# The MLP's matmuls in another order, and wide matmuls that stream short runs of columns of the high and low half in turn

## The chip, the cores and the metric

One core of one Trainium2 chip runs the whole program. The metric is the device time of one execution in microseconds (us). Before the change it is 2932.01 us, the median of two runs (2931.5 and 2932.52 us). The profile below is of one other execution of the same program.

## What is computed

Two transformer-like blocks, one after the other, on a sequence of 256 tokens with 2048 channels, all in float32. The change touches the MLP at the end of the first block:

```python
h = rms_norm(x, norm_mlp_g[l]) @ w_mlp_up[l]        # 2048 -> 8192
x = x + jnp.square(jax.nn.relu(h)) @ w_mlp_down[l]  # 8192 -> 2048
```

The rest (four branches with a recurrence, pooling, a short convolution and attention, gates, a second block with two attentions, a convolutional feed-forward and a gated embedding) is untouched.

## The kernel before, in words

**Product in three terms.** Each float32 weight and each float32 activation is held as a high part (`wh`, and columns 0 to 255 of an activation tile) and a low part (`wl`, and columns 256 to 511 of the same tile). A product is high x high + high x low + low x high. The activation tile `x` is [128, 512]: 256 tokens of the high half, then 256 tokens of the low half, 1024 bytes further on. A **wide** matmul (line 699) has the high weights as its stationary operand and streams all 512 columns of `x`; the two halves land in two halves of one PSUM row `ps[:, g, t, :]`. A **narrow** matmul (line 704) has the low weights and streams the 256 high columns; it adds to the first half of the same row. At the end of a unit ScalarE copies the second half out (line 1100, `bcopy`), and VectorE adds the two halves (line 1722, `summ`).

**Pieces.** Weights come in pieces of 512 rows by 256 columns: one DMA of 512 KB into a ring of four `raw` slots, a ScalarE cast to `w_high` (line 1085), a VectorE subtraction to `w_low` (line 1652). A piece is four k tiles (k = 0 to 3) by two output tiles (t = 0, 1), so it takes 8 wide and 8 narrow matmuls, each with its own load of 128 x 128 weights. PE waits once ahead of a piece for `split_done`, which says that both parts of all its weights are there, and its last matmul increments `w_used`, which lets ScalarE cast into the slot again. So the order within a piece changes neither wait.

**Phases.** A list of phases (`plan()`) orders the work: each has a number of units (two output tiles each) and pieces per unit. The MLP is `mlp_up0, mlp_down0, mlp_up1, mlp_down1, ... mlp_down3`: eight phases of 8 units x 4 pieces = 32 pieces, hence 256 wide and 256 narrow matmuls in each. In the MLP a piece's order is, for each k, wide, narrow (t = 0), wide, narrow (t = 1). In all other phases it is wide, wide, narrow, narrow. Folded phases (`mix_*` among them) issue no wide matmul: they stream the high half (line 694) and the low half (line 696) of `x` as two narrow ones with the same weights, into the same 256 columns.

Other matmuls between phases matter here only once: the float32 matmuls of lines 747 and 748 (sums of squares over partitions), each of which shows as two passes over its 256 columns.

Of the kernel before, what the change touches and what calls it, by code (L numbers as in the profile page):

```python
# [24 lines left out]
P = 128  # L25
S = 256
# [63 lines left out]
class Phase:  # L90
# [19 lines left out]
    "squared": {"resid": [1, 1], "mix": [1, 1], "accsq": [1, 1, 1, 1]},  # L110
    "sq_added": {"resid": [1, 1], "mix": [1, 1], "accsq": [1, 1, 1, 1]},
}


def folded(ph, j):

    return ph.kind.startswith("branch") or ph.kind == "ple" or last_direct(ph, j)
# [116 lines left out]
def build(nc, A, out):  # L234
# [5 lines left out]
    with ExitStack() as ctx:  # L240
# [8 lines left out]
        wh = sb("w_high", [P, RING, 4 * S], F32R)  # L249
        wl = sb("w_low", [P, RING, 4 * S], F32R)  # L250
# [15 lines left out]
        ps = ctx.enter_context(nc.psum_tensor("ps_gemm", [P, 2, 2, 2 * S], F32))  # L266
# [398 lines left out]
        def _(pe):  # L665
            pe.sem_inc(w_used, RING)

            def high(t):
                return t[:, 0:S]

            def piece(ph, x_in, need, i, j, s, need_tile=None):

                n, g, at = unit_no(ph, i, j), bank(ph, j), slot(ph, j, s)
                if s == 0:
                    pe.wait_ge(summed, n + 1)
                if need:
                    need(i, j, s)
                halved = ph.name == "proj_0" and s < 2
                if halved:
                    pe.wait_ge(half_low, 2 * s + j + 1)  # L680
                else:
                    pe.wait_ge(split_done, piece_no(ph, i, j, s) + 1 + RING)
                for k in range(4):
                    if halved and k == 2:
                        pe.wait_ge(split_done, 2 * s + j + 1 + RING)
                    if need_tile:
                        need_tile(s, j, k)
                    x = x_in(i, j, 4 * s + k)
                    first = s == 0 and k == 0
                    final = s == ph.ppu - 1 and k == 3  # L690
                    def high_product(t):
                        o = k * S + t * P
                        if folded(ph, j):
                            nc.tensor.matmul(ps[:, g, t, 0:S], wh[:, at, o:o + P], high(x),  # L694
                                             start=first, stop=False, skip_group_check=True)
                            nc.tensor.matmul(ps[:, g, t, 0:S], wh[:, at, o:o + P], x[:, S:2 * S],  # L696
                                             start=False, stop=False, skip_group_check=True)
                        else:
                            nc.tensor.matmul(ps[:, g, t, :], wh[:, at, o:o + P], x,  # L699
                                             start=first, stop=False, skip_group_check=True)  # L700

                    def low_product(t):
                        o = k * S + t * P
                        return nc.tensor.matmul(ps[:, g, t, 0:S], wl[:, at, o:o + P], high(x),  # L704
                                                start=False, stop=final, skip_group_check=True)
                    if not ph.name.startswith("mlp_"):
                        high_product(0)
                        high_product(1)
                        low_product(0)
                        last = low_product(1)  # L710
                    else:
                        for t in range(2):
                            high_product(t)
                            last = low_product(t)
                last.then_inc(w_used, 1)

            def units(ph, x_in, need=None, once=None, need_tile=None, at=(0, 3)):
# [34 lines left out]
            for _ in range(3):  # L752
                last = nc.tensor.matmul(pm[:, 3, :], sqacc[:, 0, 0:P], sqacc[:].rearrange("p o n -> p (o n)"),
                                        start=True, stop=True)
# [59 lines left out]
            for c in range(4):  # L814
                last = nc.tensor.matmul(pm[:, 3, 0:S], ones, G[:, 16 + c, :], start=(c == 0), stop=(c == 3))
# [5 lines left out]
            for k in range(KT):  # L821
                c = 8 * HEADS * (k // 4) + HEADS * (k % 4)
                nc.tensor.matmul(pm[0:5 * HEADS, 0, 0:S], wf_s[:, c:c + 5 * HEADS], act_a[:, k, 0:S], start=(k == 0),
                                 stop=(k == KT - 1), skip_group_check=True)
                last = nc.tensor.matmul(pm[0:HEADS, 0, 0:S], wf_s[:, c:c + HEADS], act_a[:, k, S:2 * S], start=False,
                                        stop=(k == KT - 1), skip_group_check=True)
# [6 lines left out]
            for c in range(BT):  # L833
                take(fill, 3)
                pe.wait_ge(lru_u, 3 * (c + 1))
                if c:
# [3 lines left out]
                                 stop=True).then_inc(lru_ps, 1)  # L840
                pe.wait_ge(pooled, c + 1)
                if c:
                    pe.wait_ge(pool_y, c)
                nc.tensor.matmul(pm[:, 2, 0:S], pool_w[:, c, :], tile(G, 25), start=True,
                                 stop=True).then_inc(pool_ps, 1)
                if c == 0:

                    pe.wait_ge(cum_ready, 1)
                    for q in range(2):
                        last = nc.tensor.transpose(pm[:, 0, 256 + 8 * q:264 + 8 * q],  # L850
                                                   PJ[0:HEADS, 32, q * P:q * P + P], ident[0:HEADS, 0:HEADS])
# [3 lines left out]
            for c in range(BT):  # L855
                take(fill, 2)
                pe.wait_ge(at_sq, c + 1)
                if c:
                    pe.wait_ge(y_high, 12 + c)
                nc.tensor.matmul(pm[:, 0, :], same_head, G[:, 16:18, :].rearrange("p o n -> p (o n)"),  # L860
                                 start=True, stop=True).then_inc(at_ssq, 1)
# [5 lines left out]
                for q in range(2):  # L867
                    last = nc.tensor.transpose(pm[:, 1, q * P:q * P + P], PJ[:, 28 + c, q * P:q * P + P], ident)
# [10 lines left out]
                for e in range(2):  # L879
                    nc.tensor.matmul(pm[:, 2 + e, 0:P], G[heads[e], 20, 0:P], G[heads[e], 21, 0:P], start=True,  # L880
                                     stop=True)
                for e in range(2):
                    last = nc.tensor.matmul(pm[:, 2 + e, P:3 * P], G[heads[e], 20, P:S], G[heads[e], 21, :],
                                            start=True, stop=True)
# [1693 lines left out]
```

## Time and profile before

| | us |
|---|---|
| median of the two timed runs | 2932.01 |
| profiled execution, first to last instruction (span) | 2929.8 |
| PE busy | 2918.4 |
| weight loads (PEld) busy | 2570.8 |
| VectorE busy | 1920.8 |
| ScalarE busy | 1510.8 |
| DMA queue of the weights | 59.6% of 16 engines' span |

PE is busy for the span's whole length; its clock in the records is the full one nearly throughout. Matmuls are pipelined, so the duration of one overlaps the next one's: what a matmul costs is the distance from its start to the start of the next, and a phase's cost is read from a window as long as the phase. The eight MLP phases lie between 753.46 and 1464.53 us of the span.

### The profile page before, as it was taken

The page shows a single profiled execution, that of the slowest core. Times are in us where ns is not written, and L with a number is a line of the kernel's source. Part 1 is how long each engine was busy: PE and PEld are TensorE (multiplying, and loading weights), DVE is VectorE, ACT ScalarE, POOL GpSimd, SP SyncE. Part 2 cuts the span into 40 slices and gives each one's busy share as a digit, 9 for nine tenths or more (in the row PEclk, how much of TensorE's full clock was granted, in tenths as well). Part 3 has the DMA queues.
Part 4 walks back from the last instruction along what each step waited for, and adds up shares of the span by engine and source line. Part 5 has one row for each costly group of instructions (what it writes and reads, how often), then busy time and mean ns, then how long its engine had stood idle before and what let it go on. Part 6 is the DMA issues. An engine that isn't in the chain of part 4 may idle for free. (4 is left out here: it accounts for less than half of the span.)

```text
span 2929.8 us, 48840 instructions
## 1 busy us (share of the span) xinstructions
PE 2918.4 (100%) x17292; PEld 2570.8 (88%) x17292; DVE 1920.8 (66%) x2209; ACT 1510.8 (52%) x1896; POOL 226.9 (8%) x191
## 2 busy tenths in 40 slices
PE   9999999999999999999999999999999999999999
PEld 7888898998888888888888888988888888888888
DVE  6696765566665656656656566655787567757775
ACT  5576644455544444444544446555665455545564
POOL 1010020102101010000200000001000000010021
PEclk9999999999999999999999999999999999999999
DMA  8666667666565666656565555556565666666555
GB/s 248 165 186 180 173 183 229 184 177 191 194 192 182 195 191 187 193 181 197 180 197 180 167 161 168 185 185 208 159 201 180 199 187 187 192 187 187 186 158 173
DMA packets 543861, 545.94 MB, mean 186 GB/s; under 512 B 17304, under 2 KB 542112, under 8 KB 543744
## 3 DMA queue, kind: packets, MB, share of 16 engines
q1 hardware_dynamic: 540576, 536.79, 59.6%
q0 software_dynamic: 2480, 7.10, 0.9%
q8 instruction: 68, 1.11, 0.2%
q10 hardware_dynamic: 688, 0.53, 0.1%
q14 instruction: 49, 0.40, 0.0%
HBM read 542.25 MB, written 2.11 MB: 186 GB/s over the span
## 5 line engine op out<-in xcount | busy, mean ns | idle before, releaser
L1652 DVE TENSOR_TENSOR w_low<-raw,w_high 128x1024 fp32r<-128x1024 f32 x1012 | 1260.2, 1258 | 780.4 <-ACT w_high L1085 775.5
L1085 ACT CAST w_high<-raw 128x1024 fp32r<-128x1024 f32 x1012 | 1049.6, 1048 | 994.1 <-PE ps_gemm L704 968.9
L699 PE MATMUL ps_gemm<-act_a,w_high 128*128 128x512 f32 x4448 | 1433.5, 395 | 3.9 <-DVE act_a L2196 1.8
L699 PE MATMUL ps_gemm<-act_b,w_high 128*128 128x512 f32 x3208 | 1044.3, 395 | 0.0
L704 PEld LDWEIGHTS ps_gemm<-act_a,w_low 128*128 128x128 f32 x4608 | 861.7, 188 | 152.0
L704 PE MATMUL ps_gemm<-act_a,w_low 128*128 128x256 f32 x4608 | 991.7, 278 | 0.0
L704 PE MATMUL ps_gemm<-act_b,w_low 128*128 128x256 f32 x3520 | 778.8, 279 | 0.0
L699 PEld LDWEIGHTS ps_gemm<-act_a,w_high 128*128 128x128 f32 x4448 | 713.0, 188 | 50.4 <-issue 5.7
L704 PEld LDWEIGHTS ps_gemm<-act_b,w_low 128*128 128x128 f32 x3520 | 652.5, 189 | 96.9
L699 PEld LDWEIGHTS ps_gemm<-act_b,w_high 128*128 128x128 f32 x3208 | 524.4, 188 | 42.4
L1722 DVE TENSOR_TENSOR summ<-ps_gemm,bcopy 128x512 f32<-128x512 f32 x220 | 150.6, 685 | 8.8 <-ACT bcopy L1100 8.8
L1100 ACT COPY bcopy<-ps_gemm 128x512 f32<-128x512 f32 x241 | 139.7, 580 | 27.4 <-PE ps_gemm L704 27.4
L2412 POOL TENSOR_TENSOR proj<-proj,summ 128x512 f32 x32 | 41.4, 1293 | 991.4 <-DVE summ L1722 991.4
L1803 DVE SCALAR_TENSOR_TENSOR gates<-summ,params,gates 128x254 f32<-128x254 f32 (+1 forms) x176 | 77.3, 481 | 16.0 <-ACT gates L1182 9.4
L2398 POOL TENSOR_TENSOR proj<-proj,summ 128x512 f32 x32 | 59.1, 1848 | 357.8 <-DVE summ L1786 357.5
L1733 DVE TENSOR_TENSOR summ<-summ,rstd 128x512 f32<-128x512 f32 x120 | 83.1, 692 | 4.2
L694 PE MATMUL ps_gemm<-act_b,w_high 128*128 128x256 f32 x312 | 81.7, 283 | 0.2 <-DVE summ L1786 0.2
L696 PE MATMUL ps_gemm<-act_b,w_high 128*128 128x256 f32 x312 | 81.6, 283 | 0.0
L1140 ACT CAST act_a<-summ 128x512 f32 (+1 forms) x32 | 19.9, 622 | 97.2 <-DVE summ L1746 97.2
L1127 ACT ACTIVATE gates<-summ 128x512 f32<-128x512 f32 (+1 forms) x40 | 25.3, 632 | 69.9 <-DVE summ L1733 69.9
L694 PEld LDWEIGHTS ps_gemm<-act_b,w_high 128*128 128x128 f32 x312 | 59.9, 192 | 0.4 <-issue 0.4
L696 PEld LDWEIGHTS ps_gemm<-act_b,w_high 128*128 128x128 f32 x312 | 59.9, 192 | 0.0
(291 smaller groups left out, 1204.5 us busy)
## 6 DMA issues: line engine op xcount, KB each, us to landing
raw<-in_w_in SPq DMA_DIRECT2D x348, 512.0 KB, 4.2
raw<-in_w_up SPq DMA_DIRECT2D x176, 512.0 KB, 3.5
raw<-in_w_mlp_up SPq DMA_DIRECT2D x128, 512.0 KB, 4.0
raw<-in_w_mlp_down SPq DMA_DIRECT2D x128, 512.0 KB, 3.5
raw<-in_w_down SPq DMA_DIRECT2D x88, 512.0 KB, 3.6
raw<-in_w_out SPq DMA_DIRECT2D x64, 512.0 KB, 4.7
raw<-in_w_branch SPq DMA_DIRECT2D x32, 512.0 KB, 4.0
raw<-in_w_ple_gate SPq DMA_DIRECT2D x32, 512.0 KB, 3.5
```

What stands on the lines that cost most here:

```text
L694: nc.tensor.matmul(ps[:, g, t, 0:S], wh[:, at, o:o + P], high(x), start=first, stop=False, skip_group_check=True)
L696: nc.tensor.matmul(ps[:, g, t, 0:S], wh[:, at, o:o + P], x[:, S:2 * S], start=False, stop=False, skip_group_check=True)
L699: nc.tensor.matmul(ps[:, g, t, :], wh[:, at, o:o + P], x, start=first, stop=False, skip_group_check=True)
L704: return nc.tensor.matmul(ps[:, g, t, 0:S], wl[:, at, o:o + P], high(x), start=False, stop=final, skip_group_check=True)
L1085: nc.scalar.copy(wh[:, at, :], raw[:, at, :]).then_inc(high_ready, 1)
L1100: nc.scalar.copy(bcopy[:, g], ps[:, g, :, S:2 * S]).then_inc(b_copied, 1)
L1652: nc.vector.tensor_tensor(wl[:, at, :], raw[:, at, :], wh[:, at, :].bitcast(F32), ALU.subtract).then_inc(split_done, 1)
L1722: nc.vector.tensor_tensor(s2, A_half, bcopy[:, g], ALU.add).then_inc(summed, 1)
L1733: nc.vector.tensor_tensor(s2, s2, r2, ALU.mult).then_inc(scaled, 1)
L1803: last = nc.vector.scalar_tensor_tensor(out=y[:, t, sh:S], in0=summ[:, g, t, 0:S - sh], scalar=pcol("conv_w2", c0 + t + 88 * tap), in1=y[: ...
L2398: nc.gpsimd.tensor_tensor(d, d, s2, ALU.add).then_inc(merged if split else epi_done, 1)
L2412: nc.gpsimd.tensor_tensor(d, d, s2, ALU.add).then_inc(epi_done, 1)
```

## The change

Three tables by phase name now choose the order and the form of the matmuls in `piece` (PE's part). The number of matmuls, the weights they load, the columns they stream and the cells of PSUM that they add to are the same; no DMA, cast, subtraction, wait or semaphore is added, removed or moved past another.

- `K_TILES_TOGETHER`: in `mlp_up0` a piece's 8 wide matmuls come first, then its 8 narrow ones; in `mlp_down0` 4 wide, 4 narrow, twice.
- `COLUMN_RUN`: in `mlp_up1` (4), `mlp_up2` (2), `mlp_up3` (16) and `mlp_down1` (64) a wide matmul streams that many columns of the high half, then as many of the low half, then the next ones of the high half, and so on. Source and destination have the same order of columns, so each column lands where it did. These four phases also go from wide, narrow, wide, narrow to wide, wide, narrow, narrow.
- `PAIRED`: `mlp_down2` and `mlp_down3` keep wide, narrow, wide, narrow. All phases outside the MLP keep their order.

```diff
+K_TILES_TOGETHER = {"mlp_up0": 4, "mlp_down0": 2}
+COLUMN_RUN = {"mlp_up1": 4, "mlp_up2": 2, "mlp_up3": 16, "mlp_down1": 64}
+PAIRED = ("mlp_down2", "mlp_down3")
...
-                for k in range(4):
-                    if halved and k == 2:
+                def high_product(k, t, run=None):
+                    o, x = k * S + t * P, x_in(i, j, 4 * s + k)
+                    first = s == 0 and k == 0
+                    if folded(ph, j):
...
+                    elif run:
+                        o3 = ps[:, g, t, :].rearrange("p (e c r) -> p c e r", e=2, r=run)
+                        nc.tensor.matmul(o3, wh[:, at, o:o + P], x.rearrange("p (e c r) -> p c e r", e=2, r=run),
+                                         start=first, stop=False, skip_group_check=True)
+                    else:
+                        nc.tensor.matmul(ps[:, g, t, :], wh[:, at, o:o + P], x,
+                                         start=first, stop=False, skip_group_check=True)
...
+                together = K_TILES_TOGETHER.get(ph.name, 1)
+                for k0 in range(0, 4, together):
+                    if halved and k0 == 2:
                         pe.wait_ge(split_done, 2 * s + j + 1 + RING)
                     if need_tile:
-                        need_tile(s, j, k)
...
-                    if not ph.name.startswith("mlp_"):
-                        high_product(0)
-                        high_product(1)
-                        low_product(0)
-                        last = low_product(1)
-                    else:
+                        need_tile(s, j, k0)
+                    if ph.name in PAIRED:
                         for t in range(2):
-                            high_product(t)
-                            last = low_product(t)
+                            high_product(k0, t)
+                            last = low_product(k0, t)
+                        continue
+                    for k in range(k0, k0 + together):
+                        for t in range(2):
+                            high_product(k, t, COLUMN_RUN.get(ph.name))
+                    for k in range(k0, k0 + together):
+                        for t in range(2):
+                            last = low_product(k, t)
                 last.then_inc(w_used, 1)
```

## Rows read from the trace of the kernel before

**Rows 1.** The page: busy time by engine, PE and its clock over forty slices.

```profile
PE 2918.4 (100%) x17292; PEld 2570.8 (88%) x17292; DVE 1920.8 (66%) x2209; ACT 1510.8 (52%) x1896; POOL 226.9 (8%) x191
...
PE   9999999999999999999999999999999999999999
...
PEclk9999999999999999999999999999999999999999
```

**Rows 2.** Who waited for whom within the MLP, us in total, times, longest.

```profile
ACT w_high L1085 <- PE ps_gemm L704: 264.7, 176, 1.8
DVE w_low L1652 <- ACT w_high L1085: 208.2, 179, 1.5
```

**Rows 3.** Windows by phase: gates_a2, w_out, the eight MLP phases, then all MLP.

```profile
core 0: us, PE busy (x) PEld busy (x) DVE busy (x) ACT busy (x) POOL busy (x), PEclk, DMA share, GB/s
439.86:529.03 89.17, 89.17 (x514) 77.80 (x513) 50.76 (x49) 40.57 (x46) 3.56 (x3) 1.00 0.74 221
664.29:753.46 89.17, 89.17 (x514) 77.80 (x513) 59.70 (x58) 46.11 (x61) 21.79 (x17) 1.00 0.59 189
753.46:843.30 89.84, 89.84 (x519) 79.04 (x517) 60.77 (x65) 43.35 (x52) 3.21 (x3) 1.00 0.60 192
843.30:932.05 88.75, 88.75 (x515) 78.25 (x514) 49.69 (x43) 37.95 (x41) 9.05 (x7) 1.00 0.61 193
932.05:1020.79 88.74, 88.74 (x514) 78.24 (x513) 58.34 (x61) 40.46 (x47) 1.29 (x1) 1.00 0.59 186
1020.79:1109.54 88.75, 88.75 (x515) 78.25 (x513) 49.70 (x43) 37.95 (x41) 9.05 (x7) 1.00 0.61 193
...
1375.78:1464.53 88.75, 88.75 (x515) 78.25 (x514) 57.00 (x57) 46.49 (x62) 19.35 (x14) 1.00 0.58 184
...
753.46:1464.53 711.07, 711.07 (x4103) 626.79 (x4102) 441.84 (x434) 325.06 (x378) 53.60 (x41) 1.00 0.60 189
```

**Rows 4.** Timeline of PE in mlp_up1: start, length, line (wide L699, narrow L704).

```profile
949.73 0.39 PE L699 MATMUL ps_gemm<-act_b,w_high 128*128 128x512 f32 x1
949.96 0.28 PE L704 MATMUL ps_gemm<-act_b,w_low 128*128 128x256 f32 x1
950.07 0.39 PE L699 MATMUL ps_gemm<-act_b,w_high 128*128 128x512 f32 x1
950.30 0.28 PE L704 MATMUL ps_gemm<-act_b,w_low 128*128 128x256 f32 x1
```

**Rows 5.** Window of mix_a2, a folded phase: 192 narrow matmuls, none wide.

```profile
529.03:552.07 23.04, 23.04 (x194) 23.04 (x193) 14.06 (x16) 9.40 (x10) 9.12 (x5) 1.00 0.56 149
```

**Rows 6.** Groups by line: the two kinds of matmul, and VectorE's and ScalarE's operations of 512 columns.

```profile
L699 PE MATMUL ps_gemm<-act_a,w_high 128*128 128x512 f32 x4448 | 1433.5, 395 | 3.9 <-DVE act_a L2196 1.8 <-DVE act_a L2192 1.1 <-DVE act_a L1883 1.1
...
L704 PE MATMUL ps_gemm<-act_a,w_low 128*128 128x256 f32 x4608 | 991.7, 278 | 0.0
...
L1722 DVE TENSOR_TENSOR summ<-ps_gemm,bcopy 128x512 f32<-128x512 f32 x220 | 150.6, 685 | 8.8 <-ACT bcopy L1100 8.8
L1733 DVE TENSOR_TENSOR summ<-summ,rstd 128x512 f32<-128x512 f32 x120 | 83.1, 692 | 4.2
...
L1100 ACT COPY bcopy<-ps_gemm 128x512 f32<-128x512 f32 x241 | 139.7, 580 | 27.4 <-PE ps_gemm L704 27.4
```

**Rows 7.** Timeline of PE at the float32 matmuls in mlp_up0, two passes of 256 columns each.

```profile
764.78 0.59 PE L747 MATMUL ps_small<-sqacc,common 128*128 128x256 f32 x2
765.21 0.59 PE L748 MATMUL ps_small<-sqacc,common 128*128 128x256 f32 x2
765.45 0.59 PE L699 MATMUL ps_gemm<-act_b,w_high 128*128 128x512 f32 x1
```

More of the change, by code:

```diff
@@ L682, in piece @@
                     pe.wait_ge(split_done, piece_no(ph, i, j, s) + 1 + RING)
-                for k in range(4):
-                    if halved and k == 2:
+                def high_product(k, t, run=None):
+                    o, x = k * S + t * P, x_in(i, j, 4 * s + k)
+                    first = s == 0 and k == 0
+                    if folded(ph, j):
+                        nc.tensor.matmul(ps[:, g, t, 0:S], wh[:, at, o:o + P], high(x),
+                                         start=first, stop=False, skip_group_check=True)
+                        nc.tensor.matmul(ps[:, g, t, 0:S], wh[:, at, o:o + P], x[:, S:2 * S],
+                                         start=False, stop=False, skip_group_check=True)
+                    elif run:
[4 more added lines that the diff above has]
+                        nc.tensor.matmul(ps[:, g, t, :], wh[:, at, o:o + P], x,
+                                         start=first, stop=False, skip_group_check=True)
@@ new lines, in low_product @@
+                def low_product(k, t):
+                    o, x = k * S + t * P, x_in(i, j, 4 * s + k)
+                    final = s == ph.ppu - 1 and k == 3
+                    return nc.tensor.matmul(ps[:, g, t, 0:S], wl[:, at, o:o + P], high(x),
+                                            start=False, stop=final, skip_group_check=True)
+                together = K_TILES_TOGETHER.get(ph.name, 1)
+                for k0 in range(0, 4, together):
+                    if halved and k0 == 2:
@@ L685, in piece @@
                         pe.wait_ge(split_done, 2 * s + j + 1 + RING)
                     if need_tile:
-                        need_tile(s, j, k)
[L688 to L697, printed above, removed]
-                        else:
-                            nc.tensor.matmul(ps[:, g, t, :], wh[:, at, o:o + P], x,
-                                             start=first, stop=False, skip_group_check=True)
@@ L702, in low_product @@
[L702 to L705, printed above, removed]
-                    if not ph.name.startswith("mlp_"):
-                        high_product(0)
-                        high_product(1)
-                        low_product(0)
-                        last = low_product(1)
-                    else:
-                        for t in range(2):
-                            high_product(t)
-                            last = low_product(t)
+                        need_tile(s, j, k0)
```

## The prediction, made before the run

> **What bounds the kernel.** I read the page first: PE is busy for 100% of the span, in every one of the forty slices, and at its full clock in all of them [rows 1]. VectorE stands at 66%, ScalarE at 52%. A page like this says only that PE is the engine; whether it is limited by its own stream or by waits that the records hide has to come from a stage. So I read the waits inside the MLP next: PE waits for nobody there. The long rows are ScalarE's cast waiting for PE to finish a slot (264.7 us in all) and VectorE's subtraction waiting for that cast (208.2 us) [rows 2]. Both engines have time over in every piece, and the slots come free at PE's pace. Therefore what PE needs for its matmuls is what the program takes, one for one, in both directions; a slower PE only gives the others more slack, and a PE faster by a fraction of a microsecond per piece would still find the weights ready.
>
> Then I took a window for each phase, since the mean of a matmul row is a latency and not a cost. Seven of the eight MLP phases take 88.74 or 88.75 us, whether they are up or down phases [rows 3] (four of the seven stand there). For 32 pieces that is 2.773 us per piece, or 347 ns for a pair of one wide and one narrow matmul. The timeline splits the pair: the wide one holds PE for 230 ns, the narrow one for about 117 ns [rows 4]. The difference of 113 ns for 256 more columns makes 0.44 ns a column. Hence 512 columns need at most 226 ns of pure streaming: the stream itself fills the pair nearly wholly, and there is little for any order to win.
>
> **The change part by part.**
>
> *What doesn't move.* The matmuls are as many as before, 16 to a piece, with 16 weight loads. The wait ahead of a piece covers both weight parts, so no narrow matmul can be early and no wide one waits for something new; the increment of `w_used` stays on a piece's last matmul. DMA, ScalarE, VectorE and GpSimd issue the same in the same order. Only PE's time per piece can change, in six of the eight phases.
>
> *Order, four phases.* `mlp_up1`, `mlp_up2`, `mlp_up3` and `mlp_down1` go from alternating (WNWN) to WWNN. The trace has this order already: `gates_a2` and `w_out`, of 32 pieces as well, take 89.17 us against 88.75 [rows 3]. That is 0.42 us more for a phase, 13 ns a piece. DMA load differs between those two (share 0.74 and 0.59) and the time doesn't, so it is the order. Four phases: 4 x 0.42 = 1.7 us.
>
> *Order, two phases.* `mlp_up0` gets 8 wide then 8 narrow, `mlp_down0` 4 and 4 twice. No phase of the trace runs so many of one kind, so I bound it. From below: as few changes of kind as that could cost nothing, the 88.75 us of an alternating phase. From above: in `mix_a2` narrow matmuls follow each other all the way, 23.04 us for 192, so 120 ns each [rows 5], 3 ns more than the 117 ns of an alternating one; with 8 narrow ones a piece that adds 27 ns, and with the 13 ns of WWNN on top 40 ns, or 1.3 us a phase. The nearest row is WWNN, which is the same thing with runs of two, so I take 0.42 us for each: 0.8 us. The `mlp_up0` window holds 1.1 us more than the others, for two float32 matmuls; they stay.
>
> *Runs of columns, four phases.* 4 x 256 = 1024 wide matmuls now read and write in a broken order. The trace shows no matmul that does this: each one streams a single contiguous stretch of 128, 256 or 512 columns. This is the term that can be large.
>
> From below: nothing. The same columns are read and written by the same number of steps; what is known to be free elsewhere is a jump between two long runs. VectorE's sum of halves reads PSUM as two runs of 256 columns with 1 KB between and takes 685 ns, against 692 ns for a contiguous operation of the same size, and ScalarE's copy reads two such runs too [rows 6]. A gain would have to come out of the 230 - 213 ns by which a wide matmul exceeds 512 columns at 2.4 GHz, the clock's level that is granted here. That is at most 17 ns, 17 us over 1024; no row shows any order of columns that wins it, but I can't exclude some.
>
> From above: PE has a slower rate in this trace. The float32 matmuls take 430 ns for two passes over 256 columns, 215 ns a pass [rows 7], where a narrow matmul has 117. A wide matmul streamed at that half rate would take 430 ns instead of 230, so 200 ns more, 51.2 us for each phase of 256 and 205 us for all four.
>
> Between these lie prices per jump. Runs of 2, 4, 16 and 64 make 256, 128, 32 and 8 runs of columns in a wide matmul, 424 over the four phases, times 256 matmuls = 108,544 run starts. At one column's time (0.44 ns) each, that is 48 us; at two, 96 us.
>
> I take nothing. The shortest run is still two neighbouring 4-byte words, starting at an even word in both memories, and the order of the columns is fixed and known ahead, without a dependence between one and the next: no row shows PE paying for an address, only for columns. It is the choice that I am least sure of, for the nearest rows are of runs a hundred times longer.
>
> The Trainium skill speaks on both sides in one place. "Advanced Engine Details and Errata", section Memory Cachelines, says of PSUM that any access pattern that isn't contiguous slows matmuls down significantly, and adds right after it that every two consecutive elements should be contiguous for best throughput. By the first sentence all four phases pay, the case of 205 us below if the slowdown is the half rate; by the second, runs of two are enough and the cost is nothing. No row of this trace tells them apart. "Vector Engine (DVE) Microarchitecture Reference", section The SBUF access granule: adjacent pairs, measured for VectorE that hops between runs of at least two words on an 8-byte boundary are free; for PE no row here shows it.
>
> **The sum.** 1.7 + 0.8 + 0 = 2.5 us. The span of the profiled execution is 2929.8 us, 2.2 us under the median of the runs; the difference lies outside the span and stays. New span 2932.3, new time 2932.01 + 2.5 = 2934.5 us, +0.1%. It is far within the 2% that a measurement of this kernel can tell from no change.
>
> **The rivals.**
>
> *A price per run (slower or about level).* Each start of a run costs PE a fixed time, since a new line is opened in one of the memories. It would fall mostly on `mlp_up2` and half as much on `mlp_up1`. For it: a long sequence of short runs is something that PE does nowhere in this trace. Against: the sum of halves on VectorE. At one column's time 2934.5 + 48 = 2982 us; at two 3030 us, slower by 3.3%. It decides at 58.6 us (2%), that is at 0.52 ns a run.
>
> *Only runs of two at half rate.* If a run must fill more than two words to feed PE at its full rate (the float32 passes show that it can be fed at half), `mlp_up2` alone goes to about 140 us: 2934.5 + 51 = 2986 us. Runs of four are then free.
>
> *Any broken order at half rate.* All four phases at about 140 us: 2934.5 + 205 = 3139 us, slower by 7%. This is the side opposite to my forecast, and one mechanism: it doesn't ask how long a run is. Against it: halves with a jump between are free for the other two engines [rows 6].
>
> *A small gain.* The streaming of both halves in turn, or long series of one kind, takes away part of what a matmul holds PE beyond its columns. With half of the 17 ns: 2934.5 - 8.7 = 2926 us. For it speaks only that this surplus exists.
>
> *The new order costs nothing.* If the 13 ns of WWNN belong to something else of those phases, the time is 2932.0. I count it with the forecast.
>
> **How the numbers follow.** Forecast 0.68 (2932 to 2937, its own range); small gain 0.06; price per run about one column 0.07; runs of two alone at half rate 0.07; price of two columns 0.06; any broken order 0.05; the rest 0.01. The predicted time is the forecast's, 2934.5. The range starts at 2926, the gain's, and goes to 2983, above the case of one column per run: 0.68 + 0.06 + 0.07 = 0.81. Faster by over 2% has no mechanism: all that the eight phases spend beyond columns at 2.4 GHz is (88.75 - 81.9) x 8 = 55 us; 0.01. Slower takes the two high cases and a bit of the spread of the others, 0.12. The rest, 0.87, is within 2%.
>
> **What would show it.** In windows by phase: `mlp_down2` and `mlp_down3` at 88.75 us as before; `mlp_up1`, `mlp_up2`, `mlp_up3`, `mlp_down1` at 89.17 all alike; `mlp_up0` at 90.3 and `mlp_down0` at 89.2. If the four differ from each other in the order 2, 4, 16, 64, there is a price per run, and its size is the difference of `mlp_up2` and `mlp_up1` over 256 x 128 run starts. If `mlp_up2` alone stands out, it is the pair. The forecast falls if any phase is longer by more than 1.5 us, or if PE waits for `w_low` inside the MLP, which now it doesn't.

## The result, and the profile after

The changed kernel takes 2970.63 us (median of two runs, 2969.86 to 2971.4) against 2932.01 us: a ratio of 1.0131, 95% interval 1.0114 to 1.0147. It is slower by 38.6 us, inside the stated range and on the forecast's side, but 36 us from the forecast's 2934.5 and with a mechanism that the forecast had at nothing. The profiled execution's span grew from 2929.8 to 2967.7 us.

The page after, in the parts that answer to [rows 1]:

```profile
PE 2956.2 (100%) x17292; PEld 2575.3 (87%) x17292; DVE 1922.5 (65%) x2209; ACT 1511.9 (51%) x1896; POOL 224.9 (8%) x191
...
PEclk9999999999999999999999999999999999999999
```

The same 17292 matmuls, the same clock, 37.8 us more of PE. Who waited for whom in the MLP, as in [rows 2]:

```profile
ACT w_high L1097 <- PE ps_gemm L707: 299.3, 182, 2.5
DVE w_low L1664 <- ACT w_high L1097: 246.1, 186, 2.4
```

PE still waits for nobody there; the others wait longer for it. So the loss is in the matmuls themselves. The windows of the eight MLP phases, in their order, with the columns of [rows 3]:

```profile
753.68:843.93 90.25, 90.25 (x517) 79.42 (x517) 60.71 (x64) 43.32 (x52) 3.20 (x3) 1.00 0.61 191
843.93:933.74 89.81, 89.81 (x513) 78.48 (x513) 49.41 (x43) 37.96 (x41) 9.03 (x7) 1.00 0.62 191
933.74:1027.61 93.87, 93.87 (x513) 78.85 (x513) 58.25 (x61) 41.13 (x47) 1.29 (x1) 1.00 0.56 176
1027.61:1116.78 89.17, 89.17 (x513) 77.80 (x513) 49.55 (x43) 37.93 (x41) 9.02 (x7) 1.00 0.62 191
1116.78:1232.01 115.23, 115.23 (x513) 81.12 (x513) 58.44 (x61) 41.23 (x47) 1.28 (x1) 1.00 0.48 146
1232.01:1320.76 88.75, 88.75 (x513) 78.25 (x513) 49.67 (x43) 37.94 (x41) 9.06 (x7) 1.00 0.60 189
1320.76:1412.07 91.31, 91.31 (x513) 78.84 (x513) 58.25 (x61) 40.40 (x47) 1.29 (x1) 1.00 0.60 181
1412.07:1502.53 90.46, 90.46 (x513) 78.48 (x513) 57.07 (x57) 46.45 (x62) 19.32 (x14) 1.00 0.57 182
```

The windows add up to 748.85 us against 711.07, so this table has the whole loss. One phase stands out, `mlp_up2` with runs of two: 115.23 - 88.75 = 26.5 us. Then `mlp_up1` (runs of 4) 5.1, `mlp_up3` (16) 2.6, `mlp_down0` 1.1, `mlp_up0` and `mlp_down1` 0.4 each. And `mlp_down3`, whose code didn't change, takes 90.46 us instead of 88.75, while `mlp_down2`, of the same code, does not: 1.7 us that no step of the prediction has. The sum is 37.8 us. The timeline of PE in `mlp_up2` (line 698 is the wide matmul with runs, line 707 the narrow one; two records are merged where it says x2):

```profile
1200.34 0.82 PE L698 MATMUL ps_gemm<-act_b,w_high 128*128 128x512 f32 x2
1200.99 0.41 PE L707 MATMUL ps_gemm<-act_b,w_low 128*128 128x256 f32 x2
1201.24 0.82 PE L698 MATMUL ps_gemm<-act_b,w_high 128*128 128x512 f32 x2
```

Two wide matmuls in runs of two hold PE for 0.65 us, 325 ns each, where [rows 4] have 230. Neither the forecast's 230 nor the half rate's 430.

### The profile page after: what moved, and what is told of

Read it like the earlier page. It is cut to its first block and busy times, and to the rows that moved or that the text cites. A ratio compares the mean times of both kernels' runs of the same rounds, so it can differ in the third digit from the quotient of the medians.

```text
span 2967.7 us, 48840 instructions
## 1 busy us (share of the span) xinstructions
PE 2956.2 (100%) x17292; PEld 2575.3 (87%) x17292; DVE 1922.5 (65%) x2209; ACT 1511.9 (51%) x1896; POOL 224.9 (8%) x191
## 5 line engine op out<-in xcount | busy, mean ns | idle before, releaser
L701 PE MATMUL ps_gemm<-act_a,w_high 128*128 128x512 f32 x4192 | 1327.5, 396 | 4.0 <-DVE act_a L2208 1.8
L707 PEld LDWEIGHTS ps_gemm<-act_a,w_low 128*128 128x128 f32 x4608 | 852.3, 188 | 168.9
L707 PE MATMUL ps_gemm<-act_a,w_low 128*128 128x256 f32 x4608 | 939.6, 278 | 0.0
L707 PEld LDWEIGHTS ps_gemm<-act_b,w_low 128*128 128x128 f32 x3520 | 640.9, 189 | 161.0 <-issue 0.2
L701 PE MATMUL ps_gemm<-act_b,w_high 128*128 128x512 f32 x2440 | 753.0, 396 | 0.0
L701 PEld LDWEIGHTS ps_gemm<-act_a,w_high 128*128 128x128 f32 x4192 | 661.3, 188 | 36.8 <-issue 5.5
L707 PE MATMUL ps_gemm<-act_b,w_low 128*128 128x256 f32 x3520 | 682.2, 280 | 0.0
L701 PEld LDWEIGHTS ps_gemm<-act_b,w_high 128*128 128x128 f32 x2440 | 379.0, 189 | 8.6
L698 PE MATMUL ps_gemm<-act_b,w_high 128*128 128x512 f32 x768 | 271.8, 437 | 0.0
L698 PEld LDWEIGHTS ps_gemm<-act_b,w_high 128*128 128x128 f32 x768 | 118.9, 189 | 0.0
L698 PE MATMUL ps_gemm<-act_a,w_high 128*128 128x512 f32 x256 | 80.4, 395 | 0.0
```

The lines of the kernel that those rows point to most:

```text
L698: nc.tensor.matmul(o3, wh[:, at, o:o + P], x.rearrange("p (e c r) -> p c e r", e=2, r=run), start=first, stop=False, skip_group_check=True)
L701: nc.tensor.matmul(ps[:, g, t, :], wh[:, at, o:o + P], x, start=first, stop=False, skip_group_check=True)
```

## The experiments

Since every phase has its own window, one kernel tries eight forms at once. All windows below have the columns of [rows 3], and each is of one execution. "Plain" means wide matmuls of one contiguous stretch; WWNN and WNWN are the two orders (wide, wide, narrow, narrow and wide, narrow, wide, narrow). A plain phase in WWNN takes 89.17 us, as `gates_a2` and `w_out` do in [rows 3]; a surplus below is over that unless another base is named. The same form in two WWNN kernels agreed within 0.5 us, but for fours (93.87 and 95.57 us) and for pairs with a jump of 256 bytes (162.98 and 164.14 us).

**Order alone.**

```diff
-COLUMN_RUN = {"mlp_up1": 4, "mlp_up2": 2, "mlp_up3": 16, "mlp_down1": 64}
+COLUMN_RUN = {}
```

> The changed kernel without its runs of columns: the order stays (8 wide then 8 narrow in mlp_up0, 4 and 4 in mlp_down0, two and two in mlp_up1, mlp_down1, mlp_up2, mlp_up3, alternating in mlp_down2 and mlp_down3), each wide matmul streams its 512 columns in one stretch. Theory 1 (the time is in the runs of columns, the order costs little): mlp_up2 falls from 115.23 to 89.17 us, mlp_up1 from 93.87 to 89.17, mlp_up3 from 91.31 to 89.17; in all 2932 + 0.4 + 1.1 + 4 x 0.42 = 2935 us. Theory 2 (the order costs much and the runs only add to it): over 2945 us. On mlp_down3, whose code did not change and which takes 90.46 us against 88.75: if the runs of the phase ahead of it are the cause it is back at 88.75 here; if it is the order of that phase it stays at 90.46.

2939.15 us against 2933.26 for the kernel before on the same chip, ratio 1.0021 (1.0011 to 1.003). `mlp_up2`, then `mlp_down2`, `mlp_up3`, `mlp_down3`:

```profile
1112.40:1201.57 89.17, 89.17 (x515) 77.80 (x514) 58.31 (x61) 40.43 (x47) 1.29 (x1) 1.00 0.60 184
1201.57:1292.03 90.46, 90.46 (x515) 78.47 (x514) 49.31 (x43) 37.92 (x41) 9.04 (x7) 1.00 0.61 190
1292.03:1381.21 89.18, 89.18 (x515) 77.80 (x514) 58.30 (x61) 40.43 (x47) 1.29 (x1) 1.00 0.59 184
1381.21:1471.66 90.45, 90.45 (x515) 78.40 (x514) 57.05 (x57) 46.45 (x62) 19.28 (x14) 1.00 0.57 182
```

The runs of columns make up all but 5.9 us of the loss, as theory 1 has it, and the four WWNN phases are at 89.17 to 89.19 as predicted. But 5.9 is more than the 3.2 us (0.4 + 1.1 + 4 x 0.42) that theory 1 adds up: now both alternating phases take 90.45 us, `mlp_down2` too, without any run of columns near. The runs of columns are not needed for the 1.7 us.

**Runs alone**, in the order of before.

```diff
+K_TILES_TOGETHER = {}
+COLUMN_RUN = {'mlp_up1': ('both', 2, 4), 'mlp_up2': ('both', 2, 2), 'mlp_up3': ('both', 2, 16), 'mlp_down1': ('both', 2, 64)}
+PAIRED = ('mlp_up0', 'mlp_down0', 'mlp_up1', 'mlp_down1', 'mlp_up2', 'mlp_down2', 'mlp_up3', 'mlp_down3')
...
-                            high_product(k0, t)
+                            high_product(k0, t, COLUMN_RUN.get(ph.name))
```

> The kernel before (alternating order in all of the MLP), with the runs of 4, 2, 16 and 64 columns in mlp_up1, mlp_up2, mlp_up3 and mlp_down1 alone. Theory 1 (a price of its own for short runs, whatever stands around the wide matmul): mlp_up2 is 26 us over 88.75, so near 114.8 us, mlp_up1 4.7 us over (93.4), mlp_up3 2.1 us over (90.9), mlp_down1 level; 2965 us in all. Theory 2 (the price arises because two wide matmuls with short runs follow each other): most of it goes, mlp_up2 under 102 us.

(In this and the next kernels an entry of `COLUMN_RUN` says which side is broken, into how many blocks the 512 columns are split, and the run length.)

2974.49 us against 2933.26, ratio 1.0142 (1.0125 to 1.0159), and in `mlp_up2`:

```profile
1114.92:1234.32 119.40, 119.40 (x514) 80.48 (x513) 58.38 (x61) 41.14 (x47) 1.28 (x1) 1.00 0.46 141
```

Theory 2 falls: two wide ones in a row aren't needed. Theory 1 has the side right and the sizes wrong, and its total of 2965 us is 9.5 us short. In this order the pairs cost 30.7 us over 88.75 instead of 26.1 over 89.17, fours 3.5 (92.24 us) and sixteens 3.4 (92.16), and `mlp_down1` with runs of 64 and the unchanged `mlp_down3` came out at 90.44 and 90.45. The order WWNN costs more where wide matmuls are plain, but saves 4.2 us (115.23 against 119.40) where runs of two stand.

**The length of the run.** WWNN in all MLP phases; plain, then runs of 128, 64, 32, 16, 8, 4 and 2.

```diff
+COLUMN_RUN = {'mlp_down0': ('both', 2, 128), 'mlp_up1': ('both', 2, 64), 'mlp_down1': ('both', 2, 32), 'mlp_up2': ('both', 2, 16), 'mlp_down2': ('both', 2, 8), 'mlp_up3': ('both', 2, 4), 'mlp_down3': ('both', 2, 2)}
```

> All eight MLP phases in the order wide, wide, narrow, narrow; mlp_up0 with one stretch, then runs of 128, 64, 32, 16, 8, 4 and 2 columns in mlp_down0, mlp_up1, mlp_down1, mlp_up2, mlp_down2, mlp_up3 and mlp_down3. Theory 1 (a fixed price per start of a run): the surplus over 89.17 us halves with every doubling of the run, so from 26 us at 2 it would be 13, 6.5, 3.3, 1.6, 0.8 and 0.4 us. The changed kernel has 4.7 us at 4 and 2.1 at 16, which doesn't fit. Theory 2 (runs of two cannot be fed at the full rate, runs of four and more can; what is left there is a shift between the clocks of PE and its surroundings): 26 us at 2, then values of 0 to 5 us at 4 to 32 that don't go by halves, and 0 at 64 and 128.

The seven phases from runs of 128 to runs of 2:

```profile
843.73:932.91 89.18, 89.18 (x514) 77.81 (x513) 49.57 (x43) 37.94 (x42) 9.02 (x7) 1.00 0.61 191
932.91:1022.08 89.17, 89.17 (x514) 77.80 (x513) 58.32 (x61) 40.44 (x48) 1.29 (x1) 1.00 0.59 185
1022.08:1112.54 90.46, 90.46 (x514) 78.62 (x513) 49.22 (x43) 37.85 (x42) 8.99 (x7) 1.00 0.61 190
1112.54:1203.86 91.32, 91.32 (x514) 78.67 (x513) 58.21 (x61) 40.40 (x48) 1.28 (x1) 1.00 0.59 181
1203.86:1296.31 92.45, 92.45 (x514) 78.80 (x513) 48.78 (x43) 37.89 (x42) 9.00 (x7) 1.00 0.59 185
1296.31:1391.88 95.57, 95.57 (x513) 79.12 (x512) 58.17 (x61) 41.76 (x48) 1.29 (x1) 1.00 0.57 174
1391.88:1507.11 115.23, 115.23 (x514) 81.19 (x513) 57.66 (x57) 47.38 (x63) 19.12 (x14) 1.00 0.46 148
```

The surplus is 0, 0, 1.3, 2.1, 3.3, 6.4 and 26.1 us. Doubling the run does not halve it between 32 and 8, and from 4 to 2 it falls fourfold: not one price per start. Runs of two are a case of their own, as theory 2 has it, but its "0 to 5" is short of the 6.4 at four columns, and that value isn't fixed either: the same form took 93.87 us in the changed kernel, with another phase ahead of it.

**Which side pays.** WWNN; only the source (SBUF) or only the destination (PSUM) has the broken order.

```diff
+                        side, e, r = run
+                        broken, plain = "p (e c r) -> p c e r", "p (c e r) -> p c e r"
+                        o3 = ps[:, g, t, :].rearrange(plain if side == "src" else broken, e=e, r=r)
+                        x3 = x.rearrange(plain if side == "dst" else broken, e=e, r=r)
```

> Part of the computation is changed: in six phases either the source or the destination of a wide matmul alone has the broken order of columns, so that products land in other tokens' columns. Order wide, wide, narrow, narrow in all MLP phases. mlp_up0 plain; mlp_down0 source alone in runs of 2, mlp_up1 destination alone in runs of 2, mlp_down1 source alone in runs of 4, mlp_up2 destination alone in runs of 4, mlp_down2 both in runs of 2, mlp_up3 source alone in runs of 16, mlp_down3 destination alone in runs of 16. Theory 1 (reading the activations from SBUF in pairs is the slow side): mlp_down0 near 115 us, mlp_up1 at 89.2. Theory 2 (adding into PSUM in pairs is): mlp_up1 near 115, mlp_down0 at 89.2. Theory 3 (each side costs, and they add): both between. mlp_down2 is near 115 in any case.

Source in pairs, destination in pairs, source in fours, destination in fours, both in pairs:

```profile
843.30:958.52 115.22, 115.22 (x514) 81.13 (x514) 46.11 (x43) 38.10 (x41) 8.97 (x7) 1.00 0.48 150
958.52:1047.71 89.19, 89.19 (x514) 77.82 (x514) 58.31 (x61) 40.46 (x47) 1.29 (x1) 1.00 0.59 184
1047.71:1141.58 93.87, 93.87 (x514) 78.85 (x514) 48.57 (x43) 38.57 (x41) 9.06 (x7) 1.00 0.58 183
1141.58:1230.75 89.17, 89.17 (x514) 77.80 (x514) 58.31 (x61) 40.45 (x47) 1.29 (x1) 1.00 0.59 184
1230.75:1345.97 115.22, 115.22 (x514) 81.11 (x514) 46.10 (x43) 38.10 (x41) 8.97 (x7) 1.00 0.47 150
```

The clearest answer of the study. The source alone costs all that both cost, 26.05 us for pairs and 4.70 for fours, and the destination alone costs at most 0.02 us. Sixteens behave alike (91.31 and 89.19). Theory 1.

**How far the next run lies.** Runs of two, but from 2, 4, 8, 16, 32, 64 and 128 blocks of columns in turn (`e`), so that the jump shrinks.

```diff
+COLUMN_RUN = {'mlp_up0': ('both', 2, 2), 'mlp_down0': ('both', 4, 2), 'mlp_up1': ('both', 8, 2), 'mlp_down1': ('both', 16, 2), 'mlp_up2': ('both', 32, 2), 'mlp_down2': ('both', 64, 2), 'mlp_up3': ('both', 128, 2), 'mlp_down3': ('both', 64, 4)}
```

> Runs of two columns throughout, but the next run lies elsewhere: source and destination take the 512 columns as e blocks and stream two columns of each block in turn. Order wide, wide, narrow, narrow in all phases. The jump between one run and the next is 1024 bytes in mlp_up0 (e = 2, the change's form), then 512, 256, 128, 64, 32 and 16 bytes in mlp_down0, mlp_up1, mlp_down1, mlp_up2, mlp_down2 and mlp_up3; mlp_down3 has runs of four columns with jumps of 32 bytes. Theory 1 (each run of two takes a whole read of a 16-byte line and uses half of it; where the next line lies doesn't matter): all seven phases with runs of two are at 115.2 us (mlp_up0 at 116.1), mlp_down3 at 89 to 95 us. Theory 2 (two places 1 KB apart disturb each other, such as a bank hit twice): only the large jumps cost, and 16 to 64 bytes are at 89.2.

Both theories fail. Jumps of 1024, 512, 256, 128, 64, 32 and 16 bytes took 116.11, 160.20, 162.98, 143.36, 140.80, 148.49 and 149.33 us. The first, which is the change's form, is by far the cheapest; not only the number of runs counts, but also what is read next. The jump of 512 bytes and, last, the runs of four with a jump of 32 bytes:

```profile
869.41:1029.61 160.20, 160.20 (x514) 83.37 (x514) 46.35 (x43) 38.27 (x41) 9.09 (x7) 1.00 0.34 107
...
1774.57:1864.60 90.03, 90.03 (x514) 78.66 (x514) 57.01 (x57) 46.44 (x62) 19.19 (x14) 1.00 0.55 176
```

With a jump of 32 bytes, twos cost 59.3 us over 89.17 and fours 0.9: at this jump it is the half-used 16 bytes that are dear. The jump has a price of its own even so: pairs pay 26 to 75 us by where the next one lies, and fours, which use their 16 bytes whole, pay 4.7 to 6.4 us at 1 KB. Since these kernels broke both sides, PSUM could have a share, so the sides were parted again. Source alone at 512 bytes, destination alone at 512; the same at 32 and at 256; fours at 32 from the source alone:

> Part of the computation is changed: source or destination alone is broken, so products land in other tokens' columns. Order wide, wide, narrow, narrow. Runs of two with a jump of 512 bytes: mlp_down0 source alone, mlp_up1 destination alone; with a jump of 32 bytes: mlp_down1 source, mlp_up2 destination; with 256 bytes: mlp_down2 source, mlp_up3 destination; mlp_down3: runs of four with a jump of 32 bytes, source alone. With both sides broken these took 160.2, 148.5 and 163.0 us, and 90.0 for the runs of four. Theory 1 (all of the price is the reading, as for the jump of 1 KB, and a line that is visited again only later costs more than one visited again at once): the three source phases take 160, 148 and 163 us, the three destination phases 89.2. Theory 2 (the extra over 115 us is the adding into PSUM with short jumps): the source phases take 115 us each, and the destination phases hold the rest, 45, 33 and 48 us over 89.2.

```profile
844.03:1004.29 160.26, 160.26 (x514) 83.38 (x513) 46.36 (x43) 38.27 (x41) 9.09 (x7) 1.00 0.35 110
1004.29:1093.48 89.19, 89.19 (x514) 77.82 (x513) 58.30 (x61) 40.44 (x47) 1.29 (x1) 1.00 0.58 180
```

The other source phases took 148.91 (32 bytes) and 164.14 us (256), the other destination phases 89.17 and 89.18, and the fours 90.02. Theory 1: all of it is reading, at each of the distances parted (32, 256, 512 and 1024 bytes).

**Runs that end in the middle of 16 bytes.** 504 columns, destination contiguous; `shift` is the first column read.

```diff
+                        halves = x.rearrange("p (e n) -> p e n", e=2)[:, :, shift:shift + 252]
+                        x3 = halves.rearrange("p e (c r) -> p c e r", r=r)
```

> Part of the computation is changed: wide matmuls stream 504 columns, and in two cases from the wrong tokens, so the output is not the reference's. Destination contiguous, order wide, wide, narrow, narrow in all phases. mlp_up0 and mlp_down0: one stretch of 504 columns, starting at column 0 and at column 2. mlp_up1 and mlp_down1: runs of 4 of the high and low half in turn, starting at column 0 (each run fills one 16-byte line) and at column 2 (each run touches two lines). mlp_up2 and mlp_down2: runs of 12, starting at column 0 (three lines) and 2 (four lines). mlp_up3: runs of 2. mlp_down3: runs of 6. Theory 1 (the price is in the number of 16-byte lines that are read; 252 lines for 504 columns cannot be read at the full rate, 126 can): mlp_down1 is as slow as mlp_up3, near 114 us, while mlp_up1 is near 93; mlp_down2 is little over mlp_up2, and mlp_down3 (168 lines) is like them. Theory 2 (the price is in the starts of runs, the alignment doesn't matter): mlp_down1 equals mlp_up1, and mlp_down3 lies between the phases of 4 and of 12.

One stretch from column 2, runs of 4 from 0, runs of 4 from 2, runs of 12 from 0, runs of 12 from 2, runs of 2, runs of 6:

```profile
843.46:931.36 87.90, 87.90 (x513) 78.05 (x512) 49.87 (x43) 37.93 (x41) 9.06 (x7) 1.00 0.62 195
931.36:1023.51 92.15, 92.15 (x513) 79.87 (x512) 58.26 (x61) 41.33 (x47) 1.30 (x1) 1.00 0.58 179
1023.51:1139.36 115.85, 115.85 (x513) 80.63 (x512) 46.09 (x43) 37.93 (x41) 8.96 (x7) 1.00 0.47 148
1139.36:1228.11 88.75, 88.75 (x513) 78.27 (x512) 58.33 (x61) 40.56 (x47) 1.29 (x1) 1.00 0.60 185
1228.11:1337.34 109.23, 109.23 (x513) 80.47 (x512) 46.09 (x43) 37.97 (x41) 9.01 (x7) 1.00 0.50 157
1337.34:1450.83 113.49, 113.49 (x513) 80.47 (x512) 58.40 (x61) 41.07 (x47) 1.28 (x1) 1.00 0.48 148
1450.83:1560.48 109.65, 109.65 (x513) 81.01 (x512) 57.70 (x57) 46.67 (x62) 19.15 (x14) 1.00 0.49 153
```

A line here is 16 bytes, four columns. The plain stretch from column 0 took 89.61 us, which holds 0.86 us of float32 matmuls, so 88.75; from column 2 it took 87.90, so moving a plain stretch costs nothing. Runs of four moved by two columns become as dear as pairs, with the same number of runs and the same jumps. So theory 2 falls: the starts alone aren't it. But theory 1, a ceiling of lines per time, falls in its second half: runs of 12 from column 2 read 168 lines in place of 126 and pay 20.5 us, 1.9 ns for each run and matmul. Runs of six, of which each has one end inside a line instead of two, pay 20.9 us over 88.75, 1.0 ns a run. That asks what a split costs each:

> Part of the computation is changed: wide matmuls stream 480 columns, most from the wrong tokens; destination contiguous. Order wide, wide, narrow, narrow. mlp_up0 one stretch. From column 2 on, so that each run begins and ends in the middle of a 16-byte line: runs of 4, 8, 16, 24 and 48 in mlp_down0, mlp_up1, mlp_down1, mlp_up2 and mlp_down2, that is 120, 60, 30, 20 and 10 runs. From column 0 on: runs of 8 and of 24 in mlp_up3 and mlp_down3. At 504 columns, 126 split runs (of 4) cost 28 us over one stretch and 42 split runs (of 12) 21 us, 42 unsplit ones 0. Theory 1 (each split end costs a fixed time until a ceiling is reached): runs of 8 near the ceiling, about 25 us over the plain phase, runs of 16, 24 and 48 at 15, 10 and 5. Theory 2 (the first split run puts the reading out of step and it stays so, whatever their number): 8, 16, 24 and 48 all cost about 20 us. The unsplit runs cost 0 to 3 us.

With 480 columns the plain phase took 87.04 us, or 86.2 without the 0.86 us of float32 matmuls that `mlp_up0` holds in this order (90.03 in the sweep against 89.17). From column 2 on, runs of 4, 8, 16, 24 and 48 took 110.11, 117.26, 103.25, 96.43 and 91.31 us. Runs of 8 from column 2, then runs of 8 and of 24 from column 0:

```profile
949.86:1067.12 117.26, 117.26 (x515) 81.15 (x514) 58.39 (x61) 41.15 (x47) 1.28 (x1) 1.00 0.46 143
...
1358.11:1446.86 88.75, 88.75 (x515) 78.85 (x514) 58.32 (x61) 40.39 (x47) 1.28 (x1) 1.00 0.60 185
1446.86:1532.20 85.34, 85.34 (x515) 77.98 (x514) 56.58 (x57) 45.89 (x62) 19.32 (x14) 1.00 0.61 190
```

Over 86.2 that is 31.1, 17.1, 10.2 and 5.1 us for 60, 30, 20 and 10 runs of 8 to 48 columns. Divided by 256 matmuls and by the runs: 2.0, 2.2, 2.0 and 2.0 ns a run. Whole-line runs of 24 were 0.8 us quicker than the plain phase, so the base is uncertain by that much; over 85.34 us the same four come to 2.1 to 2.3 ns. So theory 1, a fixed price for each run that starts and ends within 16 bytes; its ceiling "near 25" does not exist, since runs of 8 cost more than twice as many runs of 4 (23.9 us, 0.8 ns a run). Twos and fours follow some other law than long runs; which, stays open.

**The 1.7 us of a phase that did not change.** The kernel before, with `mlp_down1` alone in WWNN, and two float32 matmuls after the fourth piece of `mlp_down2`.

```diff
+            def kick():
+                nc.tensor.matmul(pm[:, 0, 0:S], ones, common[:, 0:S], start=True, stop=False)
+                nc.tensor.matmul(pm[:, 0, 0:S], ones, common[:, 0:S], start=False, stop=True)
```

> No runs of columns. The kernel before, but mlp_down1 in the order wide, wide, narrow, narrow, and two float32 matmuls (into a free bank, used by nobody) after the fourth piece of mlp_down2. Theory 1 (alternating wide and narrow matmuls run in one of two rhythms, 88.75 or 90.45 us a phase, whichever they fall into at the start, and stay in it until something breaks the sequence): mlp_up0, mlp_down0, mlp_up1 at 89.8, 88.75, 88.75; mlp_down1 89.17; mlp_up2 90.45; mlp_down2 near 90 with the two extra matmuls, and after them at the fast rhythm, so mlp_up3 and mlp_down3 at 88.75. Theory 2 (the 1.7 us belong to mlp_down2 and mlp_down3 and their surroundings, such as their DMAs): mlp_up2 is at 88.75 and mlp_down3 at 90.45.

`mlp_up2`, `mlp_down2` and `mlp_up3`, all three alternating:

```profile
1110.01:1200.46 90.45, 90.45 (x515) 78.40 (x514) 58.26 (x61) 40.45 (x47) 1.29 (x1) 1.00 0.59 182
1200.46:1290.29 89.83, 89.83 (x519) 78.46 (x518) 49.14 (x43) 37.88 (x41) 9.06 (x7) 1.00 0.61 191
1290.29:1379.04 88.75, 88.75 (x515) 77.63 (x514) 58.36 (x61) 40.41 (x47) 1.29 (x1) 1.00 0.59 186
```

Theory 1. The other five phases, too, came out as foretold: 89.84, 88.75, 88.75, 89.18 and, in `mlp_down3`, 88.75 us. The alternating order has two rhythms. Behind one WWNN phase `mlp_up2` ran in the slow one; after the two foreign matmuls the fast one was back, and it stayed. That a WWNN stretch ahead always brings the slow one is not shown: in the changed kernel `mlp_down2` ran fast right behind `mlp_up2`, which is in WWNN with runs of two, and the last experiment has a plain case.

**The alternating order everywhere.** `if not folded(ph, j)` in place of `if ph.name in PAIRED`, no runs.

> Wide, narrow, wide, narrow in all phases that have wide matmuls, no runs of columns: the order of the MLP before given to the other phases too. Some 700 pieces outside the MLP now take 2.7867 us. Theory 1 (one of two rhythms): in the fast one they take 2.7733 us, 9 us less in all, near 2924 us; in the slow one 2.8266 us, up to 28 us more. After a folded or mixed stretch either may come, so 2915 to 2955 us, with single phases at 88.75 or 90.45 us and hardly anything between. Theory 2 (the alternating order is 13 ns a piece faster wherever it stands): 2923 to 2925 us.

2953.93 us against 2933.53, both medians, and a ratio of 1.0054 (1.0036 to 1.0073). Of six executions four took 2953.6 to 2955.4 us and two 2940.1 us; the profiled one is of the four. That other stretches ran in the fast rhythm in the two would fit, but no trace of them shows it. `gates_a3`, `mlp_down1` and `ffn_down1`:

```profile
556.28:646.74 90.46, 90.46 (x515) 78.42 (x514) 51.10 (x49) 40.67 (x46) 2.50 (x2) 1.00 0.69 196
...
1027.56:1116.30 88.74, 88.74 (x514) 77.61 (x513) 49.67 (x43) 37.84 (x41) 9.06 (x7) 1.00 0.61 193
2553.16:2643.61 90.45, 90.45 (x514) 78.40 (x513) 51.23 (x48) 39.01 (x43) 9.02 (x7) 1.00 0.63 197
```

Mostly slow before the MLP and behind it, fast within: theory 1, and the slow side won. The order that is cheapest at its best costs 20.4 us in all, by the medians. This trace also has two turns the other way. Four pieces ahead of the two float32 matmuls in `slots0` (at 1482.23 us), and four a little behind them:

```profile
1471.13:1482.23 11.10, 11.10 (x67) 9.70 (x66) 6.64 (x8) 5.92 (x8) 2.69 (x2) 1.00 0.59 187
1485.91:1497.22 11.31, 11.31 (x67) 9.81 (x66) 7.00 (x8) 4.68 (x5) 0.00 (x0) 1.00 0.66 204
```

That is 2.775 us a piece ahead and 2.828 behind: here the same two matmuls that turned `mlp_up0` from slow to fast turned fast to slow. In `ffn_up0` four float32 matmuls did so too (three pieces in 8.32 us ahead, 8.48 behind).

**A version against the kernel before.** Alternating in `ffn_up0` to `ffn_up2` as well, with the same two float32 matmuls behind the sum of squares there.

```diff
+                nc.tensor.matmul(pm[:, 0, 0:S], ones, common[:, 0:S], start=True, stop=False)
+                nc.tensor.matmul(pm[:, 0, 0:S], ones, common[:, 0:S], start=False, stop=True)
```

> The kernel before, with wide, narrow, wide, narrow in ffn_up0, ffn_down0, ffn_up1, ffn_down1 and ffn_up2 too, and two float32 matmuls into a free bank right behind the four that sum the squares in ffn_up0. In the kernel that alternates everywhere these phases ran in the slow rhythm (2.8266 us a piece); two float32 matmuls turned the slow rhythm into the fast one in the kick. Theory 1 (the two turn the rhythm here too): 232 pieces at 2.7733 instead of 2.7867 us, 3.1 us less, and 0.9 us more for the two matmuls: 2931 us, 0.08% faster. Theory 2 (which rhythm comes is not set by them): slow, 232 x 0.040 = 9.3 us more, near 2943 us.

2929.8 us against 2932.26, ratio 0.9991 (0.9982 to 1.0). Three pieces of `ffn_up0` ahead of all its float32 matmuls, then `ffn_down0`:

```profile
2110.50:2118.82 8.32, 8.32 (x50) 7.28 (x49) 8.29 (x9) 4.38 (x5) 0.00 (x0) 1.00 0.59 180
...
2268.45:2357.20 88.75, 88.75 (x514) 77.62 (x514) 48.39 (x48) 38.83 (x43) 0.00 (x0) 1.00 0.63 200
```

All five phases ran in the fast rhythm, as theory 1 foretold, and the profiled span is 2927.5 us against 2929.8. But its reason needs a correction. `ffn_up0` was fast already ahead of its float32 matmuls, right behind a plain WWNN stretch. With four of them it had gone from fast to slow in the kernel that alternates everywhere; with six it stayed fast. So the two additional ones kept the fast rhythm; they had none to bring back. The kernel without them, all else as here, was not run. The gain of 0.1% has an interval that reaches to 1.0, so it is not told from no change.

## Why the prediction was right or wrong

**What bounds the kernel: right.** PE waited for nobody in the MLP before and after, and the eight windows hold 37.8 of the 37.9 us by which the span grew.

**What doesn't move: right.** As many matmuls, no new wait.

**Order, four phases: right to the hundredth.** 89.17 us in `mlp_down1`, and in all four once the runs were gone; read from phases that had this order already. The 0.42 us a phase is against the fast rhythm of the alternating order; against its slow one (90.45) WWNN is the cheaper order by 1.3 us.

**Order, two phases: right for `mlp_up0` by luck, low for `mlp_down0`.** `mlp_up0` took 90.25 us against 90.3 foretold, but two errors cancel in it. The prediction puts 1.1 us of the old window down to the two float32 matmuls; they take 0.86, and the other 0.23 were the four slow pieces shown below. And the new order cost 0.64 us over 88.75 (90.25 - 0.86 = 89.39), not 0.42. `mlp_down0` took 89.81 against 89.2, 1.06 us for the order, inside the bound of 1.3 us. One neighbour phase was taken for two forms that differ.

**"Only PE's time per piece can change, in six of the eight phases": wrong.** `mlp_down3` lost 1.7 us. The step took a phase's cost as its code's alone. Before the change its row read 88.75 us, and nothing in seven equal windows shows that this form has a second rhythm; the first four pieces of `mlp_up0` did show it, ahead of the float32 matmuls: 11.32 us for four, 2.83 a piece. I had read the phases only whole.

```profile
753.46:764.78 11.32, 11.32 (x67) 9.81 (x66) 6.69 (x8) 5.91 (x8) 2.68 (x2) 1.00 0.58 189
```

**Runs of columns, "I take nothing": the step that failed.** It cost 26.06 us for twos, 4.70 for fours, 2.14 for sixteens and 0 for 64, together 32.9 of the 37.8 us. The reason given, that PE pays for columns and not for addresses, is wrong for its reads: they pay for runs that leave 16 bytes half used and, much less, for short runs of whole 16 bytes that lie 1 KB apart (1.3 us at 32 columns to 6.4 at four). The evidence from VectorE and ScalarE came from runs of 256 columns, and at such lengths PE pays nothing either (89.18 us with runs of 128). It said nothing about two. That the time still lies in the stated range, and within 2%, is the width of the range and the small share of the eight phases, not the forecast's mechanism: the forecast's own range ended at 2937. The bounds held: each phase lies between 0 and the 51.2 us of half rate. But the distance kernel passed that bound (163 us for 256-byte jumps, 74 over 89.17), so the half rate is no ceiling of PE.

**The rivals.** "A price per run" foretold a loss spread as 256 : 128 : 32 : 8 over runs of 2, 4, 16 and 64, and 48 us in all. The spread was steeper from 2 to 4 (26.06 to 4.70 where it has a half) and flatter from 4 to 16 (4.70 to 2.14 where it has a quarter), and the sum 32.9. "Only runs of two at half rate" foretold the place, `mlp_up2`, with twice the size, and free fours. The truth has a part of each. In time, 2970.6 us lies between the forecast and the first of these rivals (2982), and it was for that rival that the range went up to 2983. "Any broken order at half rate" fell with runs of 64.

**The two sentences of the Trainium skill.** Of PSUM the rule that any pattern that isn't contiguous slows matmuls down has no support here: the destination alone in pairs cost at most 0.02 us a phase, with jumps of 32, 256, 512 and 1024 bytes. The sentence next to it, that pairs are enough, agrees with the traces. Runs of one column were not tried. What decided stands in the same section of the Trainium skill's "Advanced Engine Details and Errata", under SBUF Cachelines: lines of 16 bytes, full rate as long as accesses fall into the same line, and at least two hits needed. Its 16 bytes agree with the runs here (fours from column 0 at 92.15 us, from column 2 at 115.85); its two hits do not suffice for PE, for pairs have two and paid 26 to 75 us. The free hops between pairs that the Trainium skill gives for VectorE in "Vector Engine (DVE) Microarchitecture Reference", section The SBUF access granule: adjacent pairs, do not carry over to PE's reads.

## What to carry to other kernels

A matmul's moving operand in float32 should be read in whole, aligned groups of four columns, and better of 64 or more where the next run is 1 KB away; the destination in PSUM could be broken in pairs here at no cost. Price such an access from the engine and the run length in question, and if no row has them, weigh both ends equally instead of taking the cheap one. And where PE is the bound, look at a phase's cost piece by piece: an order of matmuls can have two rhythms, which a few other matmuls in between can turn either way, and then a comparison of two phases is not yet a comparison of two orders.

## What was not expected of the hardware

Reading pairs from places 16 to 512 bytes apart costs PE 51.6 to 75.0 us per 256 wide matmuls, two to three times the price of places 1 KB apart (26 us). Each run of 8 or more columns that starts and ends inside 16 bytes costs 2.0 to 2.3 ns. Alternating wide and narrow matmuls take 2.773 or 2.827 us a piece, for hundreds of microseconds on end, and two float32 matmuls switched between them in both directions. What keeps the two rhythms apart and what decides between them, and why places 1 KB apart are cheaper, the runs don't show.
